# Reordering turns, gated rows and weight splits between the products of a two-mixer encoder

### What does this kernel compute?

```python
def dilated_mixer(h, w_in, w_out):
    proj = h @ w_in                                   # 1024 -> 10 blocks of 8 heads x 128
    for g, (window, dil) in enumerate(A_GROUPS):      # (128,1), (512,4), (2048,16)
        q, k, v = ...
        o, lse = dilated_window_attention(q, k, v, slopes[g], window, dil)
        outs.append(o); lses.append(lse)
    wts = jax.nn.softmax(jnp.stack(lses), axis=0)     # the joint weights
    o = jnp.sum(wts[..., None] * jnp.stack(outs), axis=0)
    y = o.reshape(B, S, A_BRANCH) * jax.nn.silu(gate)
    return y @ w_out
```

### What does the change do?

Each `turn` of pair 0 stands one product later than before, so that the first product has one turn beside it instead of two, and the last turn stands beside the first product of pair 1. VectorE's multiplication of the first gated row moves ahead of the two weight sums that follow product p5. The sixteen small copies that scatter the joint weights to block order go from VectorE to ScalarE, at the same place in the list; the weighting of probabilities waits for them. In the last head, the split of group 2 leaves p4 and goes into the tail, and in the tail each turn has an output step behind it, ahead of its weighting, while group splits stand between other steps.

```diff
@@ def beside(r):
-        0: {"p1": [("late",), ("turn", 0, 0), ("turn", 0, 1)],
-            "p6": [("weigh", 0, 0), ("turn", 0, 2)],
-            "p2": [("weigh", 0, 1), ("turn", 0, 3)],
-            "p7": [("weigh", 0, 2), ("turn", 1, 0)],
-            "p5": [("weigh", 0, 3), ("gated", 0), ("turn", 1, 1)],
-            "p4": [("weigh", 1, 0), ("turn", 1, 2)],
-            "p3": [("weigh", 1, 1), ("turn", 1, 3), ("score", "s0", 0)]},
-        1: {"p1": [("weigh", 1, 2), ("score", "s0", 1), ("max", 0, 0)],
+        0: {"p1": [("late",), ("turn", 0, 0)],
+            "p6": [("weigh", 0, 0), ("turn", 0, 1)],
+            "p2": [("weigh", 0, 1), ("turn", 0, 2)],
+            "p7": [("weigh", 0, 2), ("turn", 0, 3)],
+            "p5": [("weigh", 0, 3), ("turn", 1, 0)],
+            "p4": [("weigh", 1, 0), ("turn", 1, 1)],
+            "p3": [("weigh", 1, 1), ("turn", 1, 2), ("score", "s0", 0)]},
+        1: {"p1": [("weigh", 1, 2), ("turn", 1, 3), ("score", "s0", 1), ("max", 0, 0)],
@@ def pair_steps(r, order):
-        "p5": [("sum", r, "c22"), ("take", r, "c22"), ("mix", w, "s1"), ("mix", w, "s2"), ("hi", w, "a12"),
+        "p5": [("sum", r, "c22")] + [("gated", 0)] * (r == 0) + [("take", r, "c22"), ("mix", w, "s1"), ("mix", w, "s2"), ("hi", w, "a12"),
@@ def last_pair():
-             "p4": [("fetch", 5), ("group", 2)], "p3": []}
+             "p4": [("fetch", 5)], "p3": []}
@@
-TAIL = [("late",), ("turn", 0, 0), ("turn", 0, 1), ("fetch", 6), ("part", 0, 0), ("part", 1, 0), ("group", 3),
-        ("weigh", 0, 0), ("turn", 0, 2), ("part", 2, 0), ("group", 4), ("weigh", 0, 1), ("turn", 0, 3), ("part", 3, 0), ("weigh", 0, 2), ("turn", 1, 0),
-        ("part", 4, 0), ("weigh", 0, 3), ("gated", 0), ("own", 0), ("turn", 1, 1), ("group", 5), ("part", 0, 1), ("part", 1, 1),
-        ("weigh", 1, 0), ("turn", 1, 2), ("part", 2, 1), ("weigh", 1, 1), ("turn", 1, 3), ("part", 3, 1), ("group", 7),
-        ("weigh", 1, 2), ("part", 4, 1), ("weigh", 1, 3), ("gated", 1), ("own", 1), ("group", 6)]
+TAIL = [("late",), ("turn", 0, 0), ("fetch", 6), ("part", 0, 0), ("weigh", 0, 0), ("turn", 0, 1), ("group", 2),
+        ("part", 1, 0), ("weigh", 0, 1), ("turn", 0, 2), ("part", 2, 0), ("group", 3), ("weigh", 0, 2), ("turn", 0, 3),
+        ("part", 3, 0), ("weigh", 0, 3), ("gated", 0), ("turn", 1, 0), ("own", 0), ("part", 4, 0), ("part", 0, 1),
+        ("weigh", 1, 0), ("turn", 1, 1), ("group", 4), ("part", 1, 1), ("weigh", 1, 1), ("turn", 1, 2), ("part", 2, 1),
+        ("weigh", 1, 2), ("turn", 1, 3), ("part", 3, 1), ("group", 5), ("weigh", 1, 3), ("gated", 1), ("own", 1),
+        ("part", 4, 1), ("group", 7), ("group", 6)]
@@ ScalarE
+            def scatter_weights(h):
+                act.wait_ge(weights_ready, h + 1)
+                for s in range(4):
+                    for d in range(4):
+                        ins = act.activation(wt_blk[32 * s:32 * s + 32, :, d], wt[32 * d:32 * d + 32, 0, :, s], ACT.Copy)
+                ins.then_inc(scattered, 1)
+
             def weigh_probs(h, b):
-                act.wait_ge(weights_ready, h + 1)
+                act.wait_ge(scattered, h + 1)
@@ VectorE
-            def scatter_weights():
-                for s in range(4):
-                    for d in range(4):
-                        ins = dve.tensor_copy(wt_blk[32 * s:32 * s + 32, :, d], wt[32 * d:32 * d + 32, 0, :, s])
-                ins.then_inc(weights_ready, 1)
```

More of the change, by code:

```diff
@@ L246 @@
 CHAIN = ["max00", "max01", "s10", "s11", "gather", "s20", "max10", "s21", "max11", "joint0", "joint1", "joint2",
-         "joint3", "joint4", "gate1a", "gate1b", "gate0a", "gate0b"]
+         "joint3", "gate1a", "gate1b", "gate0a", "gate0b"]
 def is_first(h):
@@ L384, in stage_a @@
         weights_ready = sem("weights_ready")
+        scattered = sem("scattered")
         prob_ready = sem("prob_ready")
@@ L717, in body @@
                         exps(h, s[1], s[2])
+                    elif s[0] == "scatter":
+                        scatter_weights(h)
                     elif s[0] == "weights":
@@ L928, in joint_softmax @@
                 dve.tensor_tensor(wt[:, 0], fac[:, 0], den[:, 1], ALU.mult)
-                chain(dve.tensor_tensor(wt[:, 1], fac[:, 1], den[:, 1], ALU.mult), h, "joint4")
-            def scatter_weights():
-                for s in range(4):
-                    for d in range(4):
-                        ins = dve.tensor_copy(wt_blk[32 * s:32 * s + 32, :, d], wt[32 * d:32 * d + 32, 0, :, s])
-                ins.then_inc(weights_ready, 1)
+                dve.tensor_tensor(wt[:, 1], fac[:, 1], den[:, 1], ALU.mult).then_inc(weights_ready, 1)
             def turn(h, s, dst, hi):
@@ L976, in body @@
                         joint_softmax(h)
-                    elif s[0] == "scatter":
-                        scatter_weights()
                     elif s[0] == "late":
```

### What does the profiler show before the change?

How to read it: one execution, slowest core, us unless ns; L and a number is a source line. 1 busy time by engine, 2 the same in 40 slices (tenths; PEclk the granted TensorE clock), 3 DMA queues, 4 the chain that set the end, 5 groups by cost and what they waited for, 6 DMA issues and landing times. The chain is left out here.

```text
span 1733.7 us, 26134 instructions
## 1 busy us (share of the span) xinstructions
PE 1635.9 (94%) x8288; PEld 1370.1 (79%) x8288; DVE 1288.4 (74%) x2177; ACT 860.6 (50%) x1791; POOL 744.8 (43%) x571
## 2 busy tenths in 40 slices
PE   3899999999999999999999989999998999999995
PEld 2787887877878878878878778789886888888884
DVE  4678687687786796785876861143997988888998
ACT  4445444444353453453454452132317877777775
POOL 5443343332332433423423332021217777777772
PEclk8999999999999999999999999989999999999998
DMA  4111111111111111111111161021101000000002
GB/s 151 42 52 43 56 62 49 42 60 43 60 43 48 54 60 53 41 57 54 60 49 38 53 226 49 11 84 37 55 0 32 18 27 27 27 27 27 4 9 115
DMA packets 39720, 88.76 MB, mean 51 GB/s; under 512 B 4592, under 2 KB 4720, under 8 KB 39408
## 3 DMA queue, kind: packets, MB, share of 16 engines
q1 hardware_dynamic: 39664, 88.04, 14.9%
HBM read 80.16 MB, written 7.86 MB: 51 GB/s over the span
## 5 line engine op out<-in xcount | busy, mean ns | idle before, releaser
L1080 PE MATMUL bankA<-hT_t,w_high 128*128 128x512 f32 x1280 | 405.7, 398 | 20.4 <-DVE w_low L787 12.9
L530 POOL TENSOR_TENSOR w_low<-w_low_raw,w_high 128x512 fp32r<-128x512 f32 x120 | 168.6, 1420 | 421.7 <-ACT w_high L622 421.7
L1080 PE MATMUL bankA<-hT_b,w_high 128*128 128x512 f32 x960 | 304.9, 399 | 14.2 <-DVE w_low L787 7.2
L1080 PEld LDWEIGHTS bankA<-hT_t,w_high 128*128 128x128 f32 x1280 | 233.1, 189 | 71.4 <-issue 15.5
L1080 PE MATMUL bankA<-hT_t,w_low 128*128 128x512 f32 x640 | 250.5, 391 | 0.0
L1080 PEld LDWEIGHTS bankA<-hT_b,w_high 128*128 128x128 f32 x960 | 175.9, 190 | 47.6 <-DVE w_low L787 12.5
L841 DVE TENSOR_TENSOR part<-bankA,part 128x512 f32<-128x512 f32 x176 | 120.3, 684 | 107.9 <-PE bankA L1080 107.7
L622 ACT ACTIVATE w_high<-w_low_raw 128x512 fp32r<-128x512 f32 x240 | 143.1, 622 | 94.4 <-PE bankA L1080 59.5
L1080 PE MATMUL bankA<-hT_b,w_low 128*128 128x512 f32 x480 | 188.6, 393 | 0.0
L546 POOL TENSOR_TENSOR qk<-part,qk 128x512 fp32r<-128x512 f32 x72 | 105.9, 1470 | 143.3 <-ACT qk L672 143.3
L787 DVE TENSOR_TENSOR w_low<-w_low_raw,w_high 128x512 fp32r<-128x512 f32 x120 | 137.0, 1168 | 8.6 <-POOL w_low_raw L524 4.4
(11 more groups left out here) (258 smaller groups left out, 3823.1 us busy)
## 6 DMA issues: line engine op xcount, KB each, us to landing
w_low_raw<-a_w_in SPq DMA_DIRECT2D x120, 256.0 KB, 2.9
w_late<-a_w_in SPq DMA_DIRECT2D x40, 256.0 KB, 2.6
X<-x_prompt SPq DMA_DIRECT2D x8, 512.0 KB, 7.7
X<-x_sample SPq DMA_DIRECT2D x8, 512.0 KB, 7.7
bias<-alibi SPq DMA_DIRECT2D x8, 512.0 KB, 3.9
gateT<-b_w_gate SPq DMA_DIRECT2D x8, 512.0 KB, 4.0
raw_o<-b_w_out SPq DMA_DIRECT2D x16, 256.0 KB, 2.7
y_heads<-gate SPq DMA_DIRECT2D x14, 256.0 KB, 2.1
```

The lines of the kernel that those rows point to most:

```text
L530: pool.tensor_tensor(weight(LO, w), raw(w), weight(HI, w), ALU.subtract).then_inc(w_split[w], 1)
L1080: ins = pe.matmul(ps[:, :], weight(a, w)[:, k * P:(k + 1) * P], tokens(c, o, k), start=(fresh and i == 0), stop=(i == last), skip_group_ch ...
```

### How long did it take before?

| what | value |
|---|---|
| time, median of 3 | 1735.71 us (1735.67 to 1737.21) |
| the profiled execution: its time, its span | 1735.51 us, 1733.7 us |
| busy PE (matmul) | 1635.9 us, 94% of the span |
| busy DVE (VectorE) | 1288.4 us, 74% |
| busy ACT (ScalarE) | 860.6 us, 50% |
| busy POOL (GpSimd) | 744.8 us, 43% |
| granted TensorE clock, mean | 0.985 |

### What was predicted before the run?

The prediction took TensorE to bound the changed part, with only its waits to win. It summed 12 - 1.5 + 6.6 - 5.5 + 2 - 4 = 9.6 us won, giving 1726 us, 8 times in 10 between 1717 and 1735.

### What happened to the run time?

The kernel now needs 0.58% less time.

The changed kernel takes 1726.6 us (median of 5, 1725.56 to 1726.66) against 1735.77 us for the kernel before on the same chip: ratio 0.9942, 95% interval 0.9928 to 0.9957. It is faster by 9.2 us. The profiled execution took 1725.56 us, its span is 1723.8 us, 9.9 us less than before.

A forecast was written before the change was run, and what follows sets the result against it.

The forecast's parts named there:

- The step on what the scatter is worth: Scatter copies moved from VectorE to ScalarE: 12 us won, less 1.5 us because vT's slack of 2.18 us is used up.
- The gap that the prediction counted on: ScalarE, where the scatter goes: a gap there takes the copies, its product snapshot being needed only one product later.
- The step on pair 0: Pair 0's turns and gated row: 6.6 us won at the turn bank, 5.5 us lost before a weighting in 7 heads.
- The tail: Last head's tail: 2 of 2.8 us won by moving the group split, about 4 us lost over eight turns.
- The stated way to the other side: Shorter turn-to-weighting distances cost 1.6 us in 7 heads, tail 8 us; late vT cancels scatter's gain: 1740 us; slower 0.09.

### Why was the prediction right, and where its terms were not?

The prediction was 1726 us, the measured time 1726.6 us: 9.6 us forecast, 9.2 measured. The direction and the main cause were right. The closeness of the sum was luck: the scatter was worth 14.5 us where 10.5 stood in the sum, the reordering of pair 0 lost 3.4 where 1.1 won was forecast, the tail lost about 0.5 in the traces where 2 was forecast, and these errors cancelled.

**The main cause is the scatter of the joint weights leaving VectorE.** Done alone on the kernel before, it took 1722.1 us against 1736.7 us, 14.5 us faster; with it undone and all else kept, the kernel took 1742.1 us, 5.5 us slower than before. Its sixteen small copies held VectorE for 2.76 us (last head) just when a finished product waited to be combined, and TensorE stood for the low weight part behind that, 12.9 us in 8 heads; on ScalarE this wait is gone. The prediction read this rightly from the timeline.

One of these copies takes a median of 203 ns on ScalarE and 160 ns on VectorE in the traces, so the move is not to a faster engine but to one that TensorE waits for less. The Trainium skill, on the page "VectorE: DVE Perf Modes", section "The TRN2 errata — SBUF-src ops pay a fixed extra latency per instruction", says that each instruction pays a fixed cost, which many small tiles pay once each, and gives ScalarE 224 cycles at 1.2 GHz plus one per element. By that a copy of 2 elements would be about 188 ns on ScalarE, an estimate; the 203 ns of the trace are near it.

**The step on what the scatter is worth was too small.** It took 12 us for the wait and then 1.5 off, on the ground that the slack between the writing of vT and its transpose (2.18 us) would be just used up and later waits shrink no further. The stretch in question, from the transpose of vT in pair 3 to the one in pair 4, shrank by 13.7 us in 8 heads. Two things were missed. A second wait, 5.5 us in 7 heads for a combined product, also hung on VectorE's lateness and went too; and a wait costs more than its row says: in one head before, two waits of 1.58 and 0.76 us widened the distances between the matmuls around them by 1.84 and 1.03 us. Against it, TensorE came to this transpose 2.9 us earlier in a head (13.7 and the new wait of 9.5 us, over 8 heads), not 1.55, overran the slack and now waits 9.5 us in 8 heads for ScalarE's vT. That a ScalarE queue laden with the scatter would limit the gain was forecast; that it cost 1.2 us a head was not. The gap that the prediction counted on was too short: before its copy of the product ScalarE stood idle for 2.14 us in the last head, and the sixteen copies take it 3.42. Moving 3.4 us of ScalarE's weighting behind vT took that wait away and gave 1715.7 us.

**The step on pair 0 was wrong in sign.** The prediction set 6.6 us won, from TensorE's wait for the bank of the second turn, against 5.5 us lost before one weighting. The first came true (0.4 us left), the second was 11.6 us in 7 heads, and the stretch from the late transpose of vT in pair 0 to the next in pair 3 grew by 3.4 us. The mechanism was as forecast: the gated row holds VectorE until TensorE's weighted sum ends, the two weight sums come later, ScalarE's splits of them later still, and the turn's copy behind those. The size was off in two places. In the last head the first sum ends 3.48 us after the start of TensorE's weighted sum and not 1.49, so it moved back by 2.0 us where 1.4 was estimated: it starts 1.3 us later, and it takes 1.38 us beside an instruction of GpSimd, where it took 0.68 before. And the shorter distance from turn to weighting leaves a wait of 4.0 us in 7 heads even with the gated row put back behind the sums. With only the gated row put back the kernel took 1719.0 us; with only the turns put back 1720.2 us. Each half would have won alone, and only their meeting loses: the row ahead of the sums delays the next turn by more than the one product that the new order leaves it.

In the last head the 1.38 us of the first sum overlap an instruction of GpSimd of 1.30 us, and the same sum takes 0.68 us where GpSimd comes later. The Trainium skill, on the page "SBUF — State Buffer", section "SBUF: two separate sides", says that GpSimd and VectorE's instructions with two inputs in SBUF, the on-chip memory, share a pair of ports that one holds for its whole instruction while the other blocks; the trace agrees. In the other six heads, where the sum takes 1.55 us, TensorE's wait is longer too, 1.69 us against 1.44. But no run has the row ahead of the sums and GpSimd out of their way, so the share of the ports in the 11.6 us is only argued.

**The tail was forecast at 2 us lost.** The split taken off VectorE's way to vT won 2.4 us (2 forecast); the turns with one output step behind them lost 2.9 (4 forecast), not as 0.4 us at each of eight turns but most of it in two waits of 1.2 us, where a group split stands in VectorE's queue ahead of a turn's subtraction. With the old tail put back the kernel took 1725.0 us, with an interval that takes in the changed kernel's time: the tail's part is nothing that these runs can measure.

**The stated way to the other side did not come about.** It had 1.6 us lost in each of 7 heads before the weighting, 8 us in the tail, and late vT giving back the scatter's gain. The first is about what happened (11.6 us in 7 heads), and the late vT took 9.5 us; but the scatter was worth 14.5 us with that wait in it, the wait for the turn bank went, and the tail lost 2.9 us and not 8.

Not forecast at all: in the profiled executions stage B, which the change doesn't touch, gave back 1.7 us, over a longer stretch at TensorE's low clock; the last section has the rows.

### What carries over to other kernels?

A burst of small copies is priced by whose queue it stands in and at which moment: look for the engine whose next instruction releases the critical one, and move the burst to a queue with a gap there, then follow that queue to its next hand-over, where a gap that is too short is paid for (here 1.2 us a head, and nothing once 3.4 us of work was moved behind the hand-over). Two reorderings that each win can lose together when one shortens a distance and the other lengthens the work in it; time each alone before taking both.

### What did the runs show of the hardware that was not expected?

The time of a stage that wasn't touched moved with TensorE's clock. In both kernels TensorE waits 4.13 us at the start of stage B's heads and comes back at half the clock, the lower of its two levels (1.2 and 2.4 GHz). Busy times by stretch (PE, weight loads, DVE, ACT, POOL), then the granted clock, DMA share and GB/s; before, then after:

```profile
1301.70:1305.80 4.10, 0.04 (x1) 0.00 (x0) 2.67 (x4) 3.67 (x7) 1.26 (x1) 0.87 0.01 2
1305.80:1311.60 5.80, 5.07 (x14) 3.75 (x15) 4.79 (x8) 4.50 (x9) 2.17 (x2) 0.51 0.00 0
1311.60:1318.00 6.40, 5.48 (x24) 4.20 (x23) 3.99 (x10) 3.94 (x10) 5.57 (x6) 1.00 0.44 143
```

```profile
1289.80:1293.90 4.10, 0.03 (x1) 0.00 (x0) 2.67 (x4) 3.67 (x7) 1.26 (x1) 0.80 0.01 2
1293.90:1305.90 12.00, 11.00 (x26) 7.89 (x27) 7.91 (x14) 7.02 (x15) 5.90 (x5) 0.50 0.18 63
1305.90:1312.00 6.10, 6.10 (x32) 5.13 (x31) 4.79 (x12) 4.24 (x10) 3.80 (x4) 1.00 0.08 29
```

After the same wait the low clock lasted about 5.7 us in one profiled execution and 12.0 us in the other, and the lead of the changed kernel fell from 11.9 us at 1305.87 us of the trace before to 9.9 us some 12 us later. The traces of the experiments fall into the same two kinds. It lasted about 6.6 us with the scatter alone and 6.0 us with ScalarE's second weighting later, and stage B took 612.4 us in both, beside 611.6 in the kernel before. It lasted about 12 us in the other four, and stage B took 613.5 to 613.8 us, beside 613.3 in the changed kernel. The kernel with the weighting later carries the whole change and has the short kind, so the long kind doesn't follow from the change alone; with one profiled execution of each kernel, what decides between them stays open. The Trainium skill, on the page "TensorE: Matmul & The Clock Gate", section "What's actually happening", has the throttled state as the default that activity releases, and these rows agree with it. Small differences between single profiles, 2 us here, should not be put down to a change before the clock's rows are compared.
